# Smaller first pieces of x and of the first weight slab, ten warm-up products, and two forget products a tile

## The chip, the cores and the metric

The kernel runs on one core of a Trainium2 chip. The metric is the time of one execution on the device in microseconds. TensorE (PE) multiplies, ScalarE (ACT) and VectorE (DVE) work on elements, GpSimd (POOL) makes low parts of weights, and SyncE (SP) issues the loads.

## What is computed

The reference is one transformer block followed by a second one of another kind, on 512 tokens of width 1024. The change touches the beginning of the first block:

```
hn = rmsnorm(h, g_mix[l])
proj = hn @ w_in[l]
rq, rk, rv, rg, fq, fk, fv, ff = jnp.split(proj, splits, axis=-1)
...
log_f = jax.nn.log_sigmoid(ff.astype(jnp.float32) + b_forget[l].astype(jnp.float32))
fox = forgetting_attention(fq, fk, fv.reshape(B, T, N_FOX_HEADS, HEAD_DIM), log_f)
```

`ff` has 8 columns, one for each head of the forgetting attention; their sums of logarithms bias its scores. Behind it come retention, the output projection, cross attention to a memory, a gated FFN, and then the second block.

## The kernel before

All activations are feature-major: 8 tiles of 128 features by 512 tokens (`h`, `xh`, `xl`). Every product of a weight with x is made of three products in the float32r type: each operand is split into a high part, which is a rounded copy made by ScalarE (`xh`, `whi`), and a low part, which is what the copy leaves out (`xl`, `wlo`). `three` (L1366) issues high times high, high times low and low times high. The gain `g_mix` is already in `xh` and `xl`; the division by the norm comes after the product.

The weights are a stream of slabs of 1024 rows by 256 columns. SP loads a slab into one of two buffers `raw`, ScalarE makes `whi` (`make_hi`, L408) once TensorE has finished the slab two places before, POOL makes `wlo` in four subtractions (L386), and TensorE does 48 products a slab. The load of slab 2 into the buffer of slab 0 waits until POOL has done the first quarter of slab 1.

Slab 0 is different, since x and weights arrive together. SP's queue is loads in this order: `par`, then four times two tiles of x and their two tiles of slab 0 (L290 to L293), slab 1, the constants, the weights of the forget columns (`wff`, eight columns in a tile of 128, the others zero), tables. For each of the four pieces ScalarE makes two tiles of `xh` and the part of `whi` (L443 to L451), and VectorE two tiles of `xl` and the part of `wlo` (L903 to L915). TensorE waits for a piece in the counter `n["lo"]` (L1449), three steps a piece, and takes its tiles for both outputs in turn, six products a tile. Until the first piece is made it multiplies the parameters with themselves 13 times (L1446).

After slab 0 TensorE makes the forget products: for each tile of x three products of 128 by 512 into the bank `att[0]`, with `wffh` from ScalarE (L454) and `wffl` from VectorE (L917). Then come slab 1, the sum of squares over features (L1462), for which VectorE has added up the squares in `rstd` (`accumulate`), and slab 2. Later VectorE multiplies `att[0]` by the inverse root, adds the bias (L933 to L935), and ScalarE takes exponent and logarithm (L482, L484).

Of the kernel before, what the change touches and what calls it, by code (L numbers as in the profile page):

```python
# [26 lines left out]
P = 128  # L27
# [26 lines left out]
POOL_WINDOWS = (2, 4, 8, 16)  # L54
PAD = 8
# [34 lines left out]
def build(nc, w_slabs, x_t, mem_t, par_d, con_d, wff_d, rope1_d, rope2_d, decay_d, sel_d, rcnt_d, ada_d, c_row, out_t):  # L90
    with ExitStack() as ctx:
# [60 lines left out]
        wffl = rg_sb("wffl", [P, KT, P], 72, F32R)  # L152
# [92 lines left out]
        x_in = [sem(f"x_in{i}") for i in range(4)]  # L245
# [29 lines left out]
        def _(sp):  # L275
# [10 lines left out]
            def load_x(u):  # L286
                sp.dma_start(h[:, 2 * u:2 * u + 2, :], x_v[:, 2 * u:2 * u + 2, :]).then_inc(x_in[u], 16)
# [96 lines left out]
        def _(pool_e):  # L384
# [7 lines left out]
            pool_e.wait_ge(norms["mix"]["lo"], 12)  # L392
# [14 lines left out]
        def _(act):  # L407
# [35 lines left out]
            for u in range(4):  # L443

                act.wait_ge(x_in[u], 32 if u < 3 else 16)
                for k in range(2 * u, 2 * u + 2):
                    nc.scalar.activation(xh[:, k, :], h[:, k, :], ACT.Copy, scale=pcol("g_mix", k)).then_inc(n["hi"], 1)
                if u == 3:
                    act.wait_ge(raw_in[0], 16)
                ks = slice(2 * u, 2 * u + 2)  # L450
                nc.scalar.activation(whi[0][:, ks, :], raw[0][:, ks, :], ACT.Copy).then_inc(n["hi"] if u < 3 else whi_ready, 1)  # L451
# [392 lines left out]
        def _(dve):  # L844
# [57 lines left out]
            for u in range(4):  # L902
                for j in range(2):  # L903
                    k = 2 * u + j
                    dve.wait_ge(n["hi"], 3 * u + j + 1)
# [3 lines left out]
                if u < 3:  # L909
                    dve.wait_ge(n["hi"], 3 * u + 3)  # L910
                else:
                    dve.wait_ge(whi_ready, 1)
                ks = slice(2 * u, 2 * u + 2)
                nc.vector.tensor_tensor(wlo[0][:, ks, :], raw[0][:, ks, :], f(whi[0][:, ks, :]), ALU.subtract  # L914
                                        ).then_inc(n["lo"], 1)  # L915
            dve.wait_ge(ff["hi"], 1)
            nc.vector.tensor_tensor(wffl[:, :, :], wff[:, :, :], f(wffh[:, :, :]), ALU.subtract).then_inc(ff["lo"], 1)  # L917
# [15 lines left out]
            link(nc.vector.tensor_tensor(ftmp[0][:, :], att[0][0:8, :], rstd[0:8, :], ALU.mult))  # L933
# [431 lines left out]
        def _(pe):  # L1365
# [577 lines left out]
```

## Time and profile before

| | us |
|---|---|
| median of three timed runs | 1402.72 |
| the three runs | 1400.03 to 1402.81 |
| the profiled execution | 1399.9 |
| its span, first to last instruction | 1398.1 |
| TensorE busy in it | 1361.8 |
| VectorE, ScalarE, POOL busy | 660.2, 619.4, 613.9 |

The span is that of the profiled execution, and 1.8 us lie around it. A busy TensorE is not one at its peak: matmuls are pipelined, and one that lasts 0.39 us starts 0.23 us after the one before. The pace is therefore read from start to start.

### The profile page before, as it was taken

How to read it: one execution, taken by the hardware profiler on the slowest of the kernel's cores; microseconds unless marked ns; L12 is line 12 of the kernel's file. 1: busy time of each engine (PE TensorE's matmuls, PEld its weight loads, DVE VectorE, ACT ScalarE, POOL GpSimd, SP SyncE). 2: the span in 40 equal slices, each digit the busy share in tenths (PEclk: the TensorE clock that was granted, in tenths of full speed). 3: DMA queues.
4: the chain of work that ended last, by engine and by line, in shares of the span. 5: the costliest groups of instructions: out<-in, count | busy, mean ns of one | idle time of the engine just before them, and what ended most of it. 6: DMA issues, size and time to landing. Idle time of an engine off the chain costs nothing.

```text
span 1398.1 us, 17303 instructions
## 1 busy us (share of the span) xinstructions
PE 1361.8 (97%) x6544; PEld 1095.2 (78%) x6544; DVE 660.2 (47%) x973; ACT 619.4 (44%) x861; POOL 613.9 (44%) x448
## 2 busy tenths in 40 slices
PE   9999999999989999999999999988999999999999
PEld 7877955788876888888888887854878888888887
DVE  5434938355433444344343316588255555554111
ACT  5555228553444443434442123587245545554111
POOL 3444320374430456555564543411325555556453
PEclk9999999999999999999999999999999999999999
DMA  7222212142220244344436433200312222323422
GB/s 267 91 90 94 87 41 81 61 173 99 91 90 1 91 144 141 135 159 141 150 135 260 177 135 105 91 31 30 121 61 90 90 90 92 118 90 135 175 96 90
DMA packets 29055, 155.23 MB, mean 111 GB/s; under 512 B 3024, under 2 KB 4176, under 8 KB 14800
## 3 DMA queue, kind: packets, MB, share of 16 engines
q1 hardware_dynamic: 29008, 154.57, 31.5%
q8 instruction: 34, 0.56, 0.2%
q14 instruction: 13, 0.11, 0.0%
HBM read 152.46 MB, written 2.10 MB: 111 GB/s over the span
## 4 chain that ended last, share of the span: by engine, by line
issue 39%; PE 30%; POOL 26%; DVE 4%; DMA 0%; POOLq 0%; ACT 0%; SPq 0%
POOL wlo L388 26%; PE lin L1368 10%; PE lin L1370 10%; PE lin L1369 10%; DVE small L1026 1%; DVE expd L1037 1%; DMA raw<-w_slabs 0%; PE lin L1571 0%; DVE xl L906 0%; DVE win L1245 0%; DVE small L1030 0%; POOLq L397 0%; DVE wlo L914 0%; PE att L1433 0%; PE att L1439 0%
## 5 line engine op out<-in xcount | busy, mean ns | idle before, releaser
L388 POOL TENSOR_TENSOR wlo<-raw,whi 128x512 fp32r<-128x512 f32 x444 | 613.7, 1413 | 768.8 <-ACT whi L415 508.2
L1368 PE MATMUL lin<-xh,whi 128*128 128x512 f32 x1072 | 420.6, 392 | 4.0 <-POOL wlo L388 3.5
L1370 PE MATMUL lin<-xh,wlo 128*128 128x512 f32 x1072 | 417.6, 390 | 0.0
L1369 PE MATMUL lin<-xl,whi 128*128 128x512 f32 x1072 | 417.4, 389 | 0.0
L415 ACT ACTIVATE whi<-raw 128x2048 fp32r<-128x2048 f32 x66 | 126.6, 1918 | 266.7 <-PE lin L1370 260.4
L1368 PEld LDWEIGHTS lin<-xh,whi 128*128 128x128 f32 x1072 | 201.3, 188 | 52.5 <-issue 5.9
L1370 PEld LDWEIGHTS lin<-xh,wlo 128*128 128x128 f32 x1072 | 201.3, 188 | 42.1
L1369 PEld LDWEIGHTS lin<-xl,whi 128*128 128x128 f32 x1072 | 201.3, 188 | 41.4 <-issue 0.5
L1368 PE MATMUL lin<-fh,whi 128*128 128x512 f32 x352 | 137.1, 390 | 0.0
L1370 PE MATMUL lin<-fh,wlo 128*128 128x512 f32 x352 | 137.0, 389 | 0.0
L1369 PE MATMUL lin<-fl,whi 128*128 128x512 f32 x352 | 137.0, 389 | 0.0
L1368 PEld LDWEIGHTS lin<-fh,whi 128*128 128x128 f32 x352 | 66.1, 188 | 14.0 <-issue 0.3
L1370 PEld LDWEIGHTS lin<-fh,wlo 128*128 128x128 f32 x352 | 66.1, 188 | 13.6
L1369 PEld LDWEIGHTS lin<-fl,whi 128*128 128x128 f32 x352 | 66.1, 188 | 13.6
L1175 DVE CUSTOM_DVE_ANT_0 adar<-adar,c_act 128x1024 f32<-128x1024 f32 x48 | 57.9, 1215 | 38.9 <-DMA adar<-ada 38.6
L1120 DVE SCALAR_TENSOR_TENSOR h<-lin,mod,h 128x512 f32<-128x512 f32 x16 | 11.9, 751 | 118.8 <-PE lin L1370 118.8
L1331 DVE SCALAR_TENSOR_TENSOR tmp<-lin,convp,tmp 128x511 f32<-128x511 f32 x44 | 31.2, 750 | 68.4 <-ACT tmp L829 68.4
L728 ACT ACTIVATE whi<-raw 128x2048 fp32r<-128x2048 f32 x22 | 42.2, 1919 | 40.6 <-PE lin L1370 40.5
L1118 DVE TENSOR_TENSOR h<-lin,h 128x512 f32<-128x512 f32 x24 | 16.4, 691 | 86.5 <-PE lin L1370 86.4
L1184 DVE TENSOR_TENSOR tmp<-lin,rstd 128x512 f32<-128x512 f32 x22 | 15.2, 692 | 83.7 <-PE lin L1370 83.5
L1368 PE MATMUL lin<-xah,whi 128*128 128x512 f32 x128 | 50.6, 395 | 0.0
L1370 PE MATMUL lin<-xah,wlo 128*128 128x512 f32 x128 | 49.9, 390 | 0.0
(320 smaller groups left out, 1925.5 us busy)
## 6 DMA issues: line engine op xcount, KB each, us to landing
raw<-w_slabs SPq DMA_DIRECT2D x111, 1024.0 KB, 4.8
adar<-ada SPq DMA_DIRECT2D x48, 512.0 KB, 5.5
h<-x_t SPq DMA_DIRECT2D x4, 512.0 KB, 6.4
decay<-decay SPq DMA_DIRECT2D x4, 512.0 KB, 7.9
out_t<-h SPq DMA_DIRECT2D x3, 512.0 KB, 8.2
raw<-w_slabs SPq DMA_DIRECT2D x4, 256.0 KB, 7.0
rope<-rope SPq DMA_DIRECT2D x2, 512.0 KB, 7.3
memx<-mem_t SPq DMA_DIRECT2D x1, 1024.0 KB, 5.9
```

What stands on the lines that cost most here:

```text
L388: return nc.gpsimd.tensor_tensor(wlo[s][:, ks, :], raw[s][:, ks, :], f(whi[s][:, ks, :]), ALU.subtract)
L415: nc.scalar.activation(whi[g % 2][:, :, :], raw[g % 2][:, :, :], ACT.Copy).then_inc(whi_ready, 1)
L728: nc.scalar.activation(whi[s][:, :, :], raw[s][:, :, :], ACT.Copy).then_inc(whi_ready, 1)
L1026: last = nc.vector.tensor_reduce(ring(j, "max")[:, e:e + 1], att[n % 4][:, 0:width(j)], AX.X, ALU.max, negate=True)
L1037: nc.vector.tensor_scalar(row, row, ring(j - 1, "inverse")[:, e:e + 1], None, ALU.mult).then_inc(a["norm"], 1)
L1118: ins = nc.vector.tensor_tensor(h[:, k, :], b[:, :], h[:, k, :], ALU.add)
L1175: return nc.vector.tensor_tensor_reduce(adar[s][:, :], adar[s][:, :], c_act[:, :], 1.0, 0.0, ALU.mult, ALU.add, total).then_inc(ada["acc"], 1)
L1184: nc.vector.tensor_tensor(tmp[s][:, :], lin[2 * p][:, :], rstd[:, :], ALU.mult).then_inc(ffn["g"], 1)
L1331: nc.vector.scalar_tensor_tensor(t[:, 1:T], b[:, 0:T - 1], convp[s][:, 4 * j:4 * j + 1], t[:, 1:T], ALU.mult, ALU.add).then_inc(ffn2["tap" ...
L1368: nc.tensor.matmul(out, whi_, xhi_, start=first, stop=False)
L1369: nc.tensor.matmul(out, whi_, xlo_, start=False, stop=False)
L1370: return nc.tensor.matmul(out, wlo_, xhi_, start=False, stop=last)
```

## The change

The list `PIECES` names the pieces of the start: tiles 0 and 1 each alone, then three pairs. SP, ScalarE and VectorE go through this list, and TensorE waits for a piece at each of its tiles (`piece_made`). A piece counts one step for each tile and one for the weights, and the wait of POOL at its first slab goes from 12 to 8 + 5 = 13. There are 10 warm-up products instead of 13.

The low part of the forget weights no longer has a tile of its own: VectorE writes its eight columns into columns 32 to 39 of `wffh`, which were zero. The products `wffh` by `xh` and `wffh` by `xl` then leave high results in rows 0 to 7 of `att[0]` and low ones in rows 32 to 39. VectorE multiplies both by the inverse root and adds them up. Rows 32 to 39 also hold low times low, which was left out before.

```diff
+PIECES = ((0, 1), (1, 2), (2, 4), (4, 6), (6, 8))
...
-            for u in range(4):
-                load_x(u)
-                ks = slice(2 * u, 2 * u + 2)
-                sp.dma_start(raw[0][:, ks, :], w_slabs[0][:, ks, :]).then_inc(x_in[u] if u < 3 else raw_in[0], 16)
+            for u, (lo, hi) in enumerate(PIECES):
+                sp.dma_start(h[:, lo:hi, :], x_v[:, lo:hi, :]).then_inc(x_in[u], 16)
+                sp.dma_start(raw[0][:, lo:hi, :], w_slabs[0][:, lo:hi, :]
+                             ).then_inc(x_in[u] if hi < KT else raw_in[0], 16)
...
-            pool_e.wait_ge(norms["mix"]["lo"], 12)
+            pool_e.wait_ge(norms["mix"]["lo"], KT + len(PIECES))
...
-            nc.vector.tensor_tensor(wffl[:, :, :], wff[:, :, :], f(wffh[:, :, :]), ALU.subtract).then_inc(ff["lo"], 1)
+            nc.vector.tensor_tensor(wffh[:, :, 32:40], wff[:, :, 0:8], f(wffh[:, :, 0:8]), ALU.subtract).then_inc(ff["lo"], 1)
...
-            link(nc.vector.tensor_tensor(ftmp[0][:, :], att[0][0:8, :], rstd[0:8, :], ALU.mult))
+            nc.vector.tensor_tensor(ftmp[0][:, :], att[0][0:8, :], rstd[0:8, :], ALU.mult)
+            link(nc.vector.tensor_tensor(ftmp[1][:, :], att[0][32:40, :], rstd[32:40, :], ALU.mult))
+            link(nc.vector.tensor_tensor(ftmp[0][:, :], ftmp[0][:, :], ftmp[1][:, :], ALU.add))
...
-            for _ in range(13):
+            for _ in range(10):
                 nc.tensor.matmul(att[2][:, 0:COLS], par[:, 0:P], par[:, 0:COLS], start=True, stop=True)
             pe.wait_ge(pair_free, 1)
-            slab_fm(0, 0, ready=lambda k: pe.wait_ge(n["lo"], 3 * (k // 2 + 1))).then_inc(slab_done, 1)
+            def piece_made(k):
+                for u, (lo, hi) in enumerate(PIECES):
+                    if lo <= k < hi:
+                        pe.wait_ge(n["lo"], u + 1 + hi)
+
+            slab_fm(0, 0, ready=piece_made).then_inc(slab_done, 1)
...
             for k in range(KT):
-                mm = three(att[0][:, :], wffh[:, k, :], wffl[:, k, :], xh[:, k, :], xl[:, k, :], k == 0, k == KT - 1)
+                nc.tensor.matmul(att[0][:, :], wffh[:, k, :], xh[:, k, :], start=(k == 0), stop=False)
+                mm = nc.tensor.matmul(att[0][:, :], wffh[:, k, :], xl[:, k, :], start=False, stop=(k == KT - 1))
```

The loops of ScalarE and VectorE over the pieces change in the same way as that of SP.

On VectorE the start of the program and the place of the forget weights stood so before (names with a number are buffers, `wlo_57` is the low part of slab 0):

```order
L906 SCALAR_TENSOR_TENSOR xl<-h,par,xh 128x512 [waits norm_mix_hi,par_in]
L906 SCALAR_TENSOR_TENSOR xl<-h,par,xh 128x512 [waits norm_mix_hi]
L914 TENSOR_TENSOR wlo_57<-raw_53,whi_55 128x512 [waits norm_mix_hi]
...
L917 TENSOR_TENSOR wffl<-wff,wffh 128x1024 [waits ff_hi]
L859 COPY rstd<-tmp_68 128x512 [waits norm_mix_sq]
```

and stand so now:

```order
L902 SCALAR_TENSOR_TENSOR xl<-h,par,xh 128x512 [waits norm_mix_hi,par_in]
L909 TENSOR_TENSOR wlo_57<-raw_53,whi_55 128x256 [waits norm_mix_hi]
L902 SCALAR_TENSOR_TENSOR xl<-h,par,xh 128x512 [waits norm_mix_hi]
L909 TENSOR_TENSOR wlo_57<-raw_53,whi_55 128x256 [waits norm_mix_hi]
L902 SCALAR_TENSOR_TENSOR xl<-h,par,xh 128x512 [waits norm_mix_hi] x2
L909 TENSOR_TENSOR wlo_57<-raw_53,whi_55 128x512 [waits norm_mix_hi]
...
L912 TENSOR_TENSOR wffh<-wff,wffh 128x8x8 [waits ff_hi]
L856 COPY rstd<-tmp_68 128x512 [waits norm_mix_sq]
```

The subtraction for tile 0 of the weights has moved ahead of the second tile of x, and the subtraction of 128x1024 has become one of 8x8 elements a partition.

On TensorE the first rows, the forget products and the first product of slab 1 stood so before (`whi_56` is slab 1):

```order
L1447 MATMUL c_act<-par 128x256 [waits par_in]
L1447 MATMUL c_act<-par 128x256 x12
L1368 MATMUL lin<-xh,whi_55 128x512 [waits norm_mix_lo,pair_free]
L1369 MATMUL lin<-xl,whi_55 128x512
L1370 MATMUL lin<-xh,wlo_57 128x512
...
L1368 MATMUL att<-xh,wffh 128x512 [waits ff_lo]
L1369 MATMUL att<-xl,wffh 128x512
L1370 MATMUL att<-xh,wffl 128x512
...
L1368 MATMUL lin<-xh,whi_56 128x512 [waits pair_free,wlo_ready]
```

and stand so now:

```order
L1444 MATMUL c_act<-par 128x256 [waits par_in]
L1444 MATMUL c_act<-par 128x256 x9
L1365 MATMUL lin<-xh,whi_55 128x512 [waits norm_mix_lo,pair_free]
L1366 MATMUL lin<-xl,whi_55 128x512
L1367 MATMUL lin<-xh,wlo_57 128x512
...
L1455 MATMUL att<-xh,wffh 128x512 [waits ff_lo]
L1456 MATMUL att<-xl,wffh 128x512
...
L1365 MATMUL lin<-xh,whi_56 128x512 [waits pair_free,wlo_ready]
```

Three warm-up products are gone, and of the forget products the third of each tile: rows 51 to 74 of the engine's program were these, 51 to 66 are now. What the first product of each engine waits for is named as before, but the counter stands at less when tile 0 is made.

## Rows read from the trace of the kernel before

**Rows 1.** Page: PE busy, clock in 40 slices; then waits of PE (us, times, longest)
```profile
PE 1361.8 (97%) x6544; PEld 1095.2 (78%) x6544; DVE 660.2 (47%) x973; ACT 619.4 (44%) x861; POOL 613.9 (44%) x448
...
PEclk9999999999999999999999999999999999999999
...
PE lin L1368 <- POOL wlo L388: 4.9, 6, 1.4
```

**Rows 2.** Timeline of PE to 10.6 us (start, us, engine, line, operation); then line 1447
```profile
8.65 1.67 PE L1447 MATMUL c_act<-par 128*128 128x256 f32 x7
10.08 0.47 PE L1368 MATMUL lin<-xh,whi 128*128 128x512 f32 x1
...
L1447 PE MATMUL c_act<-par x26: 379/380/796, 3.0 to 9.9; 128*128 128x256 f32 x26
```

**Rows 3.** Timeline of ACT, then of DVE, to 17 us: the four pieces
```profile
7.08 1.33 ACT L447 ACTIVATE xh<-h,par 128x512 fp32r<-128x512 f32 x2 [2.53 <-DMA raw<-w_slabs]
...
7.92 1.42 DVE L906 SCALAR_TENSOR_TENSOR xl<-h,par,xh 128x512 fp32r<-128x512 f32 x2 [7.92 <-ACT xh L447]
9.25 0.69 DVE L914 TENSOR_TENSOR wlo<-raw,whi 128x512 fp32r<-128x512 f32 x1
...
11.49 0.68 DVE L914 TENSOR_TENSOR wlo<-raw,whi 128x512 fp32r<-128x512 f32 x1
...
13.42 0.69 DVE L914 TENSOR_TENSOR wlo<-raw,whi 128x512 fp32r<-128x512 f32 x1
...
15.35 0.69 DVE L914 TENSOR_TENSOR wlo<-raw,whi 128x512 fp32r<-128x512 f32 x1
```

**Rows 4.** DMA issues at 1.19 and 1.66 us: count, KB, us from issue to landing
```profile
h<-x_t SPq DMA_DIRECT2D x1, 512.0 KB, 4.0
...
raw<-w_slabs SPq DMA_DIRECT2D x1, 256.0 KB, 5.4
```

**Rows 5.** Timeline of PE: forget products, slab 1, sum of squares, slab 2 begin
```profile
21.10 0.39 PE L1368 MATMUL att<-xh,wffh 128*128 128x512 f32 x1
...
26.54 0.39 PE L1368 MATMUL lin<-xh,whi 128*128 128x512 f32 x1
...
37.42 1.02 PE L1462 MATMUL att<-rstd,con 128*128 128x512 f32 x2
...
39.08 0.48 PE L1368 MATMUL lin<-xh,whi 128*128 128x512 f32 x1
```

**Rows 6.** Timeline of ACT, DVE and POOL, 17 to 37 us
```profile
17.80 1.06 ACT L454 ACTIVATE wffh<-wff 128x1024 fp32r<-128x1024 f32 x1
...
26.18 1.92 ACT L415 ACTIVATE whi<-raw 128x2048 fp32r<-128x2048 f32 x1 [5.24 <-DMA raw<-w_slabs]
...
18.89 1.33 DVE L917 TENSOR_TENSOR wffl<-wff,wffh 128x1024 fp32r<-128x1024 f32 x1 [2.85 <-ACT wffh L454]
...
28.64 6.48 DVE L863 TENSOR_TENSOR rstd<-rstd,tmp 128x512 f32<-128x512 f32 x4 [2.87 <-ACT tmp L459]
...
17.84 1.30 POOL L388 TENSOR_TENSOR wlo<-raw,whi 128x512 fp32r<-128x512 f32 x1 [17.39 <-ACT whi L415]
...
19.09 2.27 POOL L388 TENSOR_TENSOR wlo<-raw,whi 128x512 fp32r<-128x512 f32 x1
...
21.32 3.17 POOL L388 TENSOR_TENSOR wlo<-raw,whi 128x512 fp32r<-128x512 f32 x2
...
28.17 6.41 POOL L388 TENSOR_TENSOR wlo<-raw,whi 128x512 fp32r<-128x512 f32 x4 [3.68 <-ACT whi L415]
```

**Rows 7.** Timeline of DVE and ACT: the forget values
```profile
47.78 0.68 DVE L933 TENSOR_TENSOR ftmp<-att,rstd 8x512 f32<-8x512 f32 x1
...
49.00 0.68 DVE L935 SCALAR_TENSOR_TENSOR ftmp<-ftmp 8x512 f32<-8x512 f32 x1
...
55.47 0.63 ACT L482 ACTIVATE ftmp<-ftmp 8x512 f32<-8x512 f32 x1
```

**Rows 8.** Timeline of PE: the first wait after the start
```profile
83.94 0.50 PE L1368 MATMUL lin<-xh,whi 128*128 128x512 f32 x1 [1.05 <-POOL wlo L388]
```

More of the change, by code:

```diff
@@ L151, in build @@
         wffh = rg_sb("wffh", [P, KT, P], 68, F32R)
-        wffl = rg_sb("wffl", [P, KT, P], 72, F32R)
         forget = sb("forget", [8, T], offset=tail)
@@ L244, in build @@
         con_in = sem("con_in")
-        x_in = [sem(f"x_in{i}") for i in range(4)]
+        x_in = [sem(f"x_in{i}") for i in range(len(PIECES))]
         tables_in = sem("tables_in")
@@ L442, in _ @@
             nc.scalar.activation(warm[:, :], pcol("g_mix"), ACT.Sqrt, scale=0.0).then_inc(pair_free, 2)
-            for u in range(4):
-                act.wait_ge(x_in[u], 32 if u < 3 else 16)
-                for k in range(2 * u, 2 * u + 2):
+            for u, (lo, hi) in enumerate(PIECES):
+                act.wait_ge(x_in[u], 32 if hi < KT else 16)
+                for k in range(lo, hi):
                     nc.scalar.activation(xh[:, k, :], h[:, k, :], ACT.Copy, scale=pcol("g_mix", k)).then_inc(n["hi"], 1)
-                if u == 3:
+                if hi == KT:
                     act.wait_ge(raw_in[0], 16)
-                ks = slice(2 * u, 2 * u + 2)
-                nc.scalar.activation(whi[0][:, ks, :], raw[0][:, ks, :], ACT.Copy).then_inc(n["hi"] if u < 3 else whi_ready, 1)
+                nc.scalar.activation(whi[0][:, lo:hi, :], raw[0][:, lo:hi, :], ACT.Copy
+                                     ).then_inc(n["hi"] if hi < KT else whi_ready, 1)
             make_hi(1)
@@ L901, in _ @@
             n = norms["mix"]
[L902 to L905, printed above, removed]
+            for u, (lo, hi) in enumerate(PIECES):
+                for k in range(lo, hi):
+                    dve.wait_ge(n["hi"], u + k + 1)
                     nc.vector.scalar_tensor_tensor(xl[:, k, :], h[:, k, :], pcol("g_mix", k), f(xh[:, k, :]),
                                                    ALU.mult, ALU.subtract).then_inc(n["lo"], 1)
-                if u < 3:
-                    dve.wait_ge(n["hi"], 3 * u + 3)
+                if hi < KT:
+                    dve.wait_ge(n["hi"], u + hi + 1)
                 else:
                     dve.wait_ge(whi_ready, 1)
-                ks = slice(2 * u, 2 * u + 2)
-                nc.vector.tensor_tensor(wlo[0][:, ks, :], raw[0][:, ks, :], f(whi[0][:, ks, :]), ALU.subtract
+                nc.vector.tensor_tensor(wlo[0][:, lo:hi, :], raw[0][:, lo:hi, :], f(whi[0][:, lo:hi, :]), ALU.subtract
                                         ).then_inc(n["lo"], 1)
             dve.wait_ge(ff["hi"], 1)
-            nc.vector.tensor_tensor(wffl[:, :, :], wff[:, :, :], f(wffh[:, :, :]), ALU.subtract).then_inc(ff["lo"], 1)
+            nc.vector.tensor_tensor(wffh[:, :, 32:40], wff[:, :, 0:8], f(wffh[:, :, 0:8]), ALU.subtract).then_inc(ff["lo"], 1)
             for u in range(4):
```

3 lines of the change are left out of this document (1 added, 2 removed).

## The prediction

> **What bounds the kernel now.** I read the head of the page first: PE is busy for 1361.8 of 1398.1 us, and the view of who waited for whom gives the weight products of the whole program 4.9 us of waiting for POOL in 6 waits [rows 1]. The reader is to see that TensorE is the limit almost everywhere, so that a change is worth what it takes from TensorE's own row of work, or from the moment at which that row begins. Everything that the diff touches lies in the first 50 us, so the rest of the reading is the timeline of that stretch, engine by engine.
>
> TensorE starts on warm-up products, 13 of two passes each. The late passes begin every (1.67 - 0.38) / 6 = 0.215 us (seven from 8.65 over 1.67 us, one lasting 0.38), so the last begins at 9.94, and the first product with data begins at 10.08. All 26 fill the 7.05 us from 3.03; at the late pace they would need 5.6, so the first few run slower, and all of that lies in the first ten products [rows 2]. The data were ready at the same moment: the first piece landed, ScalarE started at 7.08, VectorE at 7.92, and the low part of the weights was done at 9.25 + 0.69 = 9.94 [rows 3]. So warm-ups and data both end at 9.94; to start earlier, both must be shortened, and the change does both.
>
> From 10.08 TensorE runs without a gap: forget products begin at 21.10, slab 1 at 26.54, the sum of squares at 37.42, slab 2 at 39.08 [rows 5]. 24 forget products take 5.44 us, 48 of slab 1 take 10.88, thus 0.2267 us each. The first wait behind the start is that at 83.94, for POOL [rows 8].
>
> What could stop an earlier TensorE is not driven by TensorE: low parts of slab 1 on POOL, which end at 21.32 + 3.17 = 24.49, the load of slab 2, which lets ScalarE go on at 26.18, and the sums of squares on VectorE, which end at 28.64 + 6.48 = 35.12 [rows 6]. These three are tied to the DMA queue and not to the products.
>
> **The change part by part.** *Warm-ups.* Three fewer, each two passes of 0.215 us: 1.29 us, so TensorE is free at 10.08 - 1.29 = 8.79 [rows 2]. If half of the pace is what the slow ones had, 1.45 / 0.215 makes 7 slow passes, which stay; the three products taken away are late ones.
>
> *First piece.* Before, x of two tiles landed at 1.19 + 4.0 = 5.19 and its weights at 1.66 + 5.4 = 7.06 [rows 4]. Half of each should land between these, say at 6.0. From ScalarE's start to the first product it was 3.0 us; one tile instead of two saves one xl of 0.67 (1.42 for two that overlap) and half of the 0.69 for wlo, so 2.0 us remain: ready at 8.0, bounds 7.2 and 9.1 [rows 3]. The warm-ups end later, so the first product starts at 8.79, 1.29 us earlier. The second tile lands between 7.1 and 7.9, is ready by 9.9, and is wanted at 8.79 + 6 x 0.2267 = 10.15: no wait.
>
> *Tiles 2 and 3.* Here part of it goes again. They are wanted at 8.79 + 12 x 0.2267 = 11.51, and before were made at 11.49 + 0.68 = 12.17 [rows 3]. The bytes ahead of them are the same. So TensorE waits until 12.28 or later. Two things could make it later by d: two more transfers to issue, and weight rows of 1 KB instead of 2 KB for two tiles. The nearest row is the first weight piece, which landed 1.87 us after the x ahead of it [rows 4]; if the time goes by rows and not by bytes, a second set of 128 rows costs that much again. Bounds 0 and 1.9, and nothing below 0, as no byte is taken away; I take 0.3, near the lower end, because the backlog behind is sorted by bytes. The later pieces come at 14.1 and 16.05, before they are wanted (15.0 and 17.7). 36 products from 12.58 end at 20.74. Of the 1.29 us only 21.10 - 20.74 = 0.36 us are left.
>
> *Forget products.* 16 in place of 24: 8 x 0.2267 = 1.81 us less on TensorE. The 16 that stay use sixteen weight columns of 128 instead of eight; their shape is as before, and with eight in use they already go at the pace of slab 1's full ones [rows 5]. VectorE's wffl of 128x1024 took 1.33 us from 18.89 [rows 6]; 64 elements a partition take a fraction. It waits for ScalarE's wffh at 18.86, so it is there before 20.74. The forget products end at 20.74 + 3.63 = 24.37.
>
> *Slab 1.* TensorE would begin it at 24.37, POOL's low parts are there at 24.49, 0.1 us later TensorE starts: 24.6 if POOL is as before. I expect POOL a little sooner. Its four subtractions took 1.30, 2.27 and twice 1.6 us, the slow one from 19.09, beside wffl [rows 6]; without wffl part of that excess goes. I take 24.5. Gain at this point: 26.54 - 24.5 = 2.0 us.
>
> The row shows one op delayed by about 1.0 us beside a VectorE instruction with two inputs in SBUF. The Trainium skill (SBUF — State Buffer, Who interferes with whom) says that such an instruction and a GpSimd one that reads SBUF exclude each other for a whole instruction, the second waiting for the first. By that rule the wait would vanish with wffl, and the sum would be the cap below, 2.2 us, in place of 1.95 with POOL unchanged.
>
> *The cap.* Slab 1 would end at 37.42 - 2.0 = 35.4. The sum of squares needs VectorE's adds, done at 35.12; they hang on the load of slab 2, issued when POOL's first part is done at 19.1, which the change does not move. TensorE passes with 0.2 us to spare; a gain over 37.42 - 35.23 = 2.2 us is cut there. Low parts of slab 2 are done at 28.17 + 6.41 = 34.58, wanted at 37.1 [rows 5, 6].
>
> *VectorE behind it.* Two more instructions: the product from PSUM (0.68, as L933) and a sum (0.68, as L935) [rows 7], some 1.35 us before the value is handed to ScalarE. That was at 49.00 + 0.68 = 49.68, and ScalarE came for it at 55.47. Shifted by 2.0 and 1.35 the value is there at 49.0, ScalarE at 53.5: hidden by 4 us. Without that cover it would delay ScalarE's later high parts by up to 1.35 us. From 37 us on ScalarE, POOL and the queue each start on what TensorE has finished, so the 2.0 us travel to the end: I found no later wait on the clock of the load queue alone. Nothing else is touched.
>
> **Sum.** Start 0.36, forget 1.81, makes 2.17; POOL's low parts cut it to 2.0. Profiled execution 1399.9 - 2.0 = 1397.9. Of the three timed runs the median is 1402.72 and the fastest 1400.03, so the profiled one was a fast one; against the median the forecast is 1402.72 - 2.0 = 1400.7.
>
> **Rivals.** *(a) POOL released, the cap binds.* Without wffl POOL ends near 24.0, TensorE starts slab 1 when the forget products end, 24.1 to 24.4, and VectorE's sums hold it to 2.2: 1400.5. For it, the 2.27 us beside wffl; against it, d of more than 0.3 hides it.
> *(b) Small pieces come late.* With d between 1.0 and 1.9 the slab ends 0.3 to 1.2 us later than before, and of the 1.81 us of the forget products 1.5 to 0.6 are left: 1401.2 to 1402.1. For it, the 1.87 us between the landings; against it, the later pieces land by bytes. The Trainium skill (DMA: Bandwidth & Descriptors, Bandwidth, under Measured) speaks against cutting transfers up: it wants 1 MB or more in each. If its rule held in this queue, (b) would be the likely case; the pieces of 256 and 512 KB here follow each other without gap.
> *(c) Slower: the clock falls in the new pause.* TensorE now stops between tile 1 and tile 2 for 0.8 us or more, just after warm-ups cut by 1.29 us. The granted clock stands at 0.9 or more of 2.4 GHz in every fortieth of the span [rows 1]. If it fell to 1.2 GHz there, the 36 products left would cost up to 0.2 us more each, +7.2, and the result is +5.2: 1407.9. It decides only if the drop lasts over 10 products. Against it: a pause of 1.05 us at 83.94 [rows 8] is followed by products in a slice whose clock is as high as before.
> *(d) More than 2.8 us.* Slab 1's load lands sooner, POOL's first part with it, and the cap moves as well. The order of bytes speaks against it: 1399.6.
> That the low part does not come out of the same pass is no rival here: the order shows 16 products.
>
> **How the numbers follow.** Forecast 0.60, (a) 0.15, (b) 0.14, (c) 0.04, (d) 0.07. About 0.2% (2.8 us) is what a measurement of this kernel can tell from no change, and the three runs of before lie 2.8 us apart; a true gain of 2.0 can be read as over 2.8 about one time in three. So faster: 0.75 x 0.35 + 0.07 x 0.9 = 0.32; slower 0.05; same 0.63. Range: below, the forecast with runs as fast as 1400.03 were, 1397.8; above, (b) and some spread, 1402.7.
>
> **What would show it.** In the changed profile: the first product with data at 8.8, a pause before tile 2 until 12.3 to 12.6, forget products from 20.4 to 20.8, slab 1 at 24.4 to 24.6, sum of squares at 35.3 to 35.5, slab 2 at 37.0, and the same offset of about 2.0 at the last product. Wrong would be: a first product later than 9.2 (landing), tile 2 after 13 (case b), a clock under 1.00 behind 10 us (case c), POOL's second part still at 2.2 us, or an offset at 40 us that is gone at the end.

## The result and the profile after

| | before | changed |
|---|---|---|
| median, us | 1401.43 (8 runs, 1399.44 to 1402.81) | 1396.80 (8 runs, 1396.14 to 1398.65) |
| span of the profiled execution | 1398.1 | 1394.9 |
| TensorE busy in it | 1361.8 | 1359.2 |
| sum of squares begins (TensorE) | 37.42 | 35.47 |
| mean of all executions timed in this case | 1400.29 (100 runs) | 1397.05 (20 runs) |

The ratio is 0.9976 with a 95% interval of 0.9965 to 0.9988: faster by 0.24% (0.12 to 0.35), or 3.4 us, where 2.0 us were forecast. One kernel's executions differ by several microseconds. Of 100 executions of the kernel before, in four sets, 21 lay between 1397.1 and 1398.5 us, 47 between 1398.7 and 1400.5, and 32 between 1402.4 and 1403.6 (one at 2179 us, an outlier, is left out), and the mean granted clock of the span goes with them: 0.995 to 0.996, 0.993 to 0.995, and mostly 0.990 to 0.991. The clock is on record for 92 of the hundred. That spread is no mere nuisance here; it turns out to be a part of the answer.

The head of the page of the changed kernel:

```profile
span 1394.9 us, 17281 instructions
...
PE 1359.2 (97%) x6530; PEld 1091.9 (78%) x6530; DVE 660.9 (47%) x976; ACT 620.2 (44%) x862; POOL 614.2 (44%) x448
```

TensorE's timeline of the changed kernel, its milestones (start, us, engine, line, operation), answering to [rows 2, 5 and 8]:

```profile
3.06 6.95 PE L1444 MATMUL c_act<-par 128*128 128x256 f32 x20 [3.06 <-DMA par<-par]
9.66 0.58 PE L1365 MATMUL lin<-xh,whi 128*128 128x512 f32 x1
...
12.65 0.50 PE L1365 MATMUL lin<-xh,whi 128*128 128x512 f32 x1
...
20.96 0.39 PE L1455 MATMUL att<-xh,wffh 128*128 128x512 f32 x1
...
24.59 0.39 PE L1365 MATMUL lin<-xh,whi 128*128 128x512 f32 x1
...
35.47 1.02 PE L1465 MATMUL att<-rstd,con 128*128 128x512 f32 x2
...
37.14 0.48 PE L1365 MATMUL lin<-xh,whi 128*128 128x512 f32 x1
...
82.00 0.50 PE L1365 MATMUL lin<-xh,whi 128*128 128x512 f32 x1 [1.05 <-POOL wlo L385]
```

The reader is to see that the offset against before is 1.95 us at the sum of squares (37.42 - 35.47), 1.94 at slab 2 (39.08 - 37.14) and 1.94 at the first wait (83.94 - 82.00), which has kept its length of 1.05 us. So the part that the diff touches gave 1.95 us in this execution. But the whole span is 3.2 us shorter.

Timeline of ScalarE, VectorE and POOL in the same stretch, answering to [rows 3 and 6]:

```profile
4.75 0.72 ACT L444 ACTIVATE xh<-h,par 128x512 fp32r<-128x512 f32 x1 [0.16 <-DMA raw<-w_slabs]
...
7.72 0.72 ACT L444 ACTIVATE xh<-h,par 128x512 fp32r<-128x512 f32 x1 [1.95 <-DMA raw<-w_slabs]
...
9.83 1.34 ACT L444 ACTIVATE xh<-h,par 128x512 fp32r<-128x512 f32 x2 [1.08 <-DMA raw<-w_slabs]
...
11.92 0.68 DVE L909 TENSOR_TENSOR wlo<-raw,whi 128x512 fp32r<-128x512 f32 x1
...
19.36 0.34 DVE L912 TENSOR_TENSOR wffh<-wff,wffh 128x64 fp32r<-128x64 f32 x1 [2.87 <-ACT wffh L451]
...
28.27 6.47 DVE L860 TENSOR_TENSOR rstd<-rstd,tmp 128x512 f32<-128x512 f32 x4 [2.99 <-ACT tmp L456]
...
18.31 5.69 POOL L385 TENSOR_TENSOR wlo<-raw,whi 128x512 fp32r<-128x512 f32 x4 [17.86 <-ACT whi L412]
```

The first piece was there for ScalarE at 4.75, the second only at 7.72, tiles 2 and 3 at 9.83, and their weights' low part at 11.92 + 0.68 = 12.60, where TensorE took them at 12.65. POOL's low parts of slab 1 took 5.69 us instead of 6.66 and were done at 24.00; TensorE came at 24.59 from its own work. The adds ended at 28.27 + 6.47 = 34.74 and held nobody.

**Where the rest is.** Followed on ScalarE, whose instructions are the same in both kernels from 21 us on, the offset (changed minus before, so that a minus is a gain) stays at -1.95 until the end of the forgetting attention, is +0.65 at 254, -0.9 at 416, -2.1 at 860, -3.2 at 1036 us, and stays there. Its jumps of more than half a microsecond all lie in the attention stages and the token norms. The windows of TensorE with the granted clock (PEclk) show why, first before, then changed (columns: stretch, us, PE busy and instructions, clock, DMA share, GB/s):

```profile
246.90:253.60 6.70, 4.40 (x31) 1.00 0.01 2
412.20:415.50 3.30, 3.30 (x17) 0.50 0.74 303
849.10:855.80 6.70, 6.70 (x19) 0.50 0.88 307
954.90:958.20 3.30, 3.26 (x11) 0.50 0.67 204
1026.60:1029.90 3.30, 3.30 (x11) 0.50 0.00 0
```

```profile
246.90:253.60 6.70, 5.51 (x20) 0.50 0.01 2
407.30:410.60 3.30, 2.79 (x12) 0.50 0.00 0
849.10:855.80 6.70, 5.95 (x22) 1.00 0.72 263
926.10:929.40 3.30, 3.30 (x16) 0.50 0.00 0
1025.10:1028.40 3.30, 3.30 (x10) 0.50 0.00 0
```

TensorE ran at half of full speed, thus at 1.2 GHz, for 17.1 us in sum between 35 and 1390 us in either execution, but over different work: before in the second half of the cross attention and for 6.8 us of the first token norm, changed for 6.8 us at the end of the forgetting attention. The DMA columns tell nothing of it. Which of the two patterns costs more is not a matter of the diff's code, unless its shift in time sets the pattern. That is the first question for the experiments, and the second is what the early part is worth on the average of many executions.

### The profile page after: what moved, and what is told of

The parts are those of the page before. It is cut to its first block, busy times and chain, and to the rows that moved or that the text cites. A ratio compares the mean times of both kernels' runs of the same rounds, so it can differ in the third digit from the quotient of the medians.

```text
span 1394.9 us, 17281 instructions
## 1 busy us (share of the span) xinstructions
PE 1359.2 (97%) x6530; PEld 1091.9 (78%) x6530; DVE 660.9 (47%) x976; ACT 620.2 (44%) x862; POOL 614.2 (44%) x448
## 4 chain that ended last, share of the span: by engine, by line
issue 39%; PE 30%; POOL 26%; DVE 4%; DMA 0%; POOLq 0%; SPq 0%; ACT 0%
POOL wlo L385 26%; PE lin L1365 10%; PE lin L1366 10%; PE lin L1367 10%; DVE small L1023 1%; DVE expd L1034 1%; DMA raw<-w_slabs 0%; PE lin L1574 0%; PE c_act L1421 0%; DVE xl L902 0%; DVE win L1242 0%; DVE small L1027 0%; POOLq L394 0%; PE att L1436 0%; DVE wlo L909 0%
```

## Experiments

The theories as stated ahead of the first runs were Shift (a fixed offset early, the remainder from low stretches), Fixed (all of the gain tied to the edit) and Start (the surplus made at the start). For each run the table gives the milestones of its profile, all low stretches (those in which the granted clock is at half) in sum between 35 and 1390 us, and the span behind the sum of squares, which takes the early part out. The column "quick pace" is the moment at which the trace's record of the granted clock begins to give 2.4 GHz; the windows give 1.00 for the time ahead of it too, but the warm-up passes there are 0.43 us apart instead of 0.215. The mean difference is against the kernel before in the same set, with its standard error.

| kernel | quick pace | first product | tile 2 | slab 1 | sum of squares | low, us | span behind | mean difference |
|---|---|---|---|---|---|---|---|---|
| before | 5.94 | 10.08 | 12.94 | 26.54 | 37.42 | 17.1 | 1360.7 | |
| before_b | 6.77 | 10.35 | 13.30 | 26.90 | 37.78 | 17.1 | 1359.6 | |
| before_c | 6.48 | 10.56 | 13.41 | 27.01 | 37.89 | 10.2 | 1357.9 | |
| changed | 7.89 | 9.66 | 12.65 | 24.59 | 35.47 | 17.1 | 1359.4 | -4.3 ± 0.6 |
| again | 7.43 | 9.43 | 12.37 | 24.16 | 35.05 | 17.1 | 1359.5 | -3.5 ± 0.5 |
| forget_only | 6.19 | 10.29 | 13.12 | 24.90 | 35.99 | 23.9 | 1362.3 | -2.8 ± 0.5 |
| pieces_only | 6.36 | 8.94 | 12.76 | 26.94 | 37.82 | 13.7 | 1359.0 | -0.6 ± 0.7 |
| idle_third | 7.25 | 9.35 | 12.31 | 25.91 | 36.79 | 17.1 | 1359.4 | -1.4 ± 0.6 |
| warm10 | 6.41 | 10.11 | 12.93 | 26.53 | 37.41 | 17.1 | 1359.5 | -1.1 ± 0.6 |
| merged_pairs10 | 5.97 | 10.88 | 13.69 | 25.47 | 36.35 | 17.1 | 1359.9 | -1.9 ± 0.7 |
| after_warm13 | 6.62 | 10.33 | 13.28 | 25.06 | 35.94 | 17.1 | 1359.6 | -1.8 ± 0.6 |
| fill_fox | 7.83 | 9.63 | 12.56 | 24.44 | 35.37 | 13.7 | 1359.6 | -3.1 ± 0.5 |
| fill_two | 6.76 | 9.09 | 12.50 | 24.46 | 35.34 | 23.9 | 1363.6 | -2.8 ± 0.6 |
| fill_all | 8.28 | 9.85 | 13.14 | 25.08 | 35.96 | 3.4 | 1358.9 | -3.6 ± 0.4 |

### The parts one by one

**forget_only.** The changed kernel with the pairs and 13 warm-ups of before:

```diff
-PIECES = ((0, 1), (1, 2), (2, 4), (4, 6), (6, 8))
+PIECES = ((0, 2), (2, 4), (4, 6), (6, 8))
...
-            for _ in range(10):
+            for _ in range(13):
```

> The forget part alone: two products a tile, low part in columns 32 to 39, with the four pairs and 13 warm-up products of before. Three theories are compared in all four runs. Shift: the change moves TensorE's work behind 35 us by a fixed amount, and what the total moves beyond that comes from stretches at the lower clock that fall on other work when the phase is another. Fixed: all of the total's gain is tied to the edit, in each part its share. Start: the gain beyond 1.95 us comes from the start of the program. Here slab 0 should start and end as before (10.1 and 21.1 us), slab 1 begin at 24.6 to 24.7, a shift of 1.85 us at the sum of squares in all theories. Total: Shift says 0.5 to 3.5 us less, with a scatter of 1 us or more between executions and low stretches at other places than before; Fixed says 2.5 to 3 us less (1.8 of 1.95 parts of 3.3); Start says 1.8 less.

Measured: median 1397.17, ratio 0.9980 (0.9969 to 0.9991), mean difference -2.8 ± 0.5 us. From the first forget product at 21.28 to slab 1 it took 3.62 us instead of 5.44: the 1.81 us are there. Slab 1 began at 24.90 and not at 24.6 to 24.7, and the shift at the sum of squares was 1.43 us and not 1.85. The adds of VectorE, behind a late slab 2, and TensorE's sum of squares (timeline of each):

```profile
29.35 6.49 DVE L860 TENSOR_TENSOR rstd<-rstd,tmp 128x512 f32<-128x512 f32 x4 [4.22 <-ACT tmp L456]
```

```profile
35.99 1.10 PE L1465 MATMUL att<-rstd,con 128*128 128x512 f32 x2
```

The adds ended at 35.84, TensorE's last product of slab 1 had begun at 35.56, and the next began 0.43 us later instead of 0.23. So the cap of the prediction did bind here, by 0.2 us. The mean is also in reach of Fixed, and 1.8 is two standard errors off, so the total alone decides nothing. The profile does: this execution had 23.9 us at half clock, and its span behind the sum of squares is 1362.3 us, 1.6 us more than before's, with the same work in it.

**pieces_only.** The pieces and the 10 warm-ups, with `wffl` and three forget products as before:

```diff
-                nc.tensor.matmul(att[0][:, :], wffh[:, k, :], xh[:, k, :], start=(k == 0), stop=False)
-                mm = nc.tensor.matmul(att[0][:, :], wffh[:, k, :], xl[:, k, :], start=False, stop=(k == KT - 1))
+                mm = three(att[0][:, :], wffh[:, k, :], wffl[:, k, :], xh[:, k, :], xl[:, k, :], k == 0, k == KT - 1)
```

> The first pieces of one tile and 10 warm-up products alone; forget products, three a tile, as before. Tile 2 should again be taken at 12.6 us, slab 0 end some 0.15 us earlier than before and slab 1 begin at about 26.4, so the shift at the sum of squares is 0.15 us. Shift: total within 1.5 us of before, whichever sign. Fixed: 0.2 to 0.4 us less. Start: 1.2 to 1.5 us less, as all of the surplus would lie here.

Measured: median 1398.71, ratio 1.0003 (0.9991 to 1.0014), mean difference -0.6 ± 0.7 us. Tile 2 came at 12.76, as expected, but slab 1 at 26.94 and not at 26.4. VectorE and TensorE of this run, timeline:

```profile
19.98 1.33 DVE L913 TENSOR_TENSOR wffl<-wff,wffh 128x1024 fp32r<-128x1024 f32 x1 [2.85 <-ACT wffh L452]
```

```profile
21.37 0.50 PE L1364 MATMUL att<-xh,wffh 128*128 128x512 f32 x1
```

`wffl` was ready at 21.31 and TensorE took the first forget product at 21.37: the load of slab 1 had landed late, and ScalarE's copies and with them this subtraction of 1.33 us fell on the path. In the changed kernel the subtraction takes 0.34 us, so the diff also removes a step that lies bare in such an execution.

**idle_third.** The changed kernel with a third forget product a tile that nobody reads:

```diff
                 nc.tensor.matmul(att[0][:, :], wffh[:, k, :], xh[:, k, :], start=(k == 0), stop=False)
+                nc.tensor.matmul(att[3], wffh[:, k, :], xh[:, k, :], start=True, stop=True)
```

> The changed kernel with a third product for each tile of the forget products, into a bank that nobody reads: the 1.81 us of TensorE time put back and nothing else. Slab 1 should begin at 24.59 + 1.81 = 26.4 and the shift against before at the sum of squares be 0.15 us. Shift: the total lies with that of the kernel before, 1399 to 1403. Fixed, with the surplus tied to VectorE's and POOL's part of the edit: the surplus of 1.3 us stays, so 1399 minus 1.3, 1398 to 1399.

Measured: median 1398.31, ratio 0.9995 (0.9983 to 1.0007), mean 1399.2. Slab 1 began at 25.91 and not at 26.4, since TensorE came to the forget products at 20.47 and not at 20.96. Against the 20 executions of the changed kernel it is 2.1 ± 0.6 us slower, for 1.81 us of products put back: within the error, the forget products are worth their own duration. POOL's low parts stayed at 5.69 us, as `wffl` was not put back. Against the kernel before it keeps a mean gain of 1.4 ± 0.6 us, which belongs to the start and to chance together.

**again.** The changed kernel unaltered.

> The changed kernel once more, unaltered, for a second profile. In all theories the early milestones are the same to 0.1 us: sum of squares at 35.4 to 35.5 us, if the data of tile 2 land as before. Shift: the low stretches of the clock in the attention stages lie at other places or have other lengths than in the first profile, and the offsets of later milestones between the two profiles jump by 0.5 us or more just there. Fixed: no jumps, the two profiles agree within 0.2 us from 35 us to the end.

Measured: median 1396.82, ratio 0.9977 (0.9965 to 0.9988). The result repeats. The early milestones did not agree to 0.1 us: 35.05 instead of 35.47, since tiles 2 and 3 reached ScalarE at 8.80 instead of 9.83. And the low stretches did not move: 6.8 us from 246.4, then 406.8, 925.6 and 1024.6, as in the first profile. So this run gave no sign for Shift; two executions can share a pattern of low stretches.

**before_b and before_c.** The kernel before unaltered, for two more profiles.

> The kernel before, unaltered, for a second profile. Late clock: the first product begins at the moment at which the warm-up passes take their quick pace / 2 + 7.1 us, or when the first pair is made, whichever is later; with a moment of 5.9 that was 10.08, and a later one, up to 7.9 seen so far, gives up to 11.0 and moves slab 1 with it, 26.5 to 27.5. Fixed start (rival): 10.1 and 26.5 again. Low stretches of the clock elsewhere than in the first profile, and a time near one of 1398, 1399.5 and 1402.7.

> The kernel before, unaltered, for a third profile; the same expectations: first product between 10.1 and 11.0 by the moment of the clock, slab 1 between 26.5 and 27.5, against 10.1 and 26.5 for a fixed start. If the time is near 1402.7, the low stretches are longer in sum than the 17.1 us of the first profile.

Measured: 1399.13 and 1397.59 us. These are the runs that settle the first question. before_b has the pattern of the changed kernel's profile: 6.8 us at half clock from 249.1, then 3.4 us each from 409.5, 928.4 and 1027.4. It is thus the fair partner for it. ScalarE's last copy of weights, first in before_b, then in the changed kernel:

```profile
1375.18 1.92 ACT L415 ACTIVATE whi<-raw 128x2048 fp32r<-128x2048 f32 x1 [8.96 <-PE lin L1370]
```

```profile
1372.71 1.92 ACT L412 ACTIVATE whi<-raw 128x2048 fp32r<-128x2048 f32 x1 [8.96 <-PE lin L1367]
```

The two are 2.31 us apart at the sum of squares (37.78 and 35.47), 2.47 at this copy, and 2.5 in the whole span (1397.4 and 1394.9). Where the low stretches fall on the same work, the shift of the start reaches the end, and nearly nothing is added. Windows of TensorE in before_c:

```profile
246.90:253.60 6.70, 3.92 (x26) 1.00 0.00 0
407.30:410.60 3.30, 1.67 (x12) 1.00 0.00 0
849.60:852.90 3.30, 3.30 (x11) 0.50 1.05 385
952.10:955.30 3.20, 3.20 (x10) 0.50 0.53 141
1023.70:1027.00 3.30, 3.30 (x11) 0.50 0.00 0
```

The same code that was at half clock for 17.1 us was so for 10.2 us here, at full clock in both attention stages, and its span behind the sum of squares is 1357.9 us instead of 1360.7. A difference of 2.8 us without any edit is as large as the whole effect in question. In the table the span behind the sum of squares goes with the low time: 1357.9 for 10.2 us, 1359.0 for 13.7, 1359.4 to 1360.7 for 17.1, and 1362.3 for 23.9 (the kernels without fills). What is left of the 3.2 us between the first two profiles, 1.3 us, is inside this.

Both also show what the start does. First product at 10.35 and 10.56, slab 1 at 26.90 and 27.01: the profiled execution of before, with 10.08 and 26.54, was an early one.

### The start

Warm-up rows (timeline) of before, of before_c with its first product, and of pieces_only with its own:

```profile
3.03 7.30 PE L1447 MATMUL c_act<-par 128*128 128x256 f32 x26 [3.03 <-DMA par<-par]
```

```profile
3.04 7.56 PE L1447 MATMUL c_act<-par 128*128 128x256 f32 x26 [3.04 <-DMA par<-par]
10.56 0.47 PE L1368 MATMUL lin<-xh,whi 128*128 128x512 f32 x1
```

```profile
3.14 6.16 PE L1443 MATMUL c_act<-par 128*128 128x256 f32 x20 [3.14 <-DMA par<-par]
8.94 0.58 PE L1364 MATMUL lin<-xh,whi 128*128 128x512 f32 x1
```

20 passes took 6.95 us in the changed kernel's profile (above) and 6.16 in that of pieces_only, from the same code. Where no data were awaited, the first product began at half the moment of the quick pace plus 7.1 us for 13 warm-ups (10.08 and 10.29 for 5.94 and 6.19) and plus 5.7 for 10 (8.94, 9.35, 9.43, 9.66 for 6.36, 7.25, 7.43, 7.89). That is what the two paces give: a microsecond more at 0.43 us a pass instead of 0.215 puts the end off by half a microsecond. before_c began later than that, at 10.56 instead of 10.3, because the first pair reached ScalarE at 7.56.

**warm10.** The kernel before with 10 warm-ups.

```diff
-            for _ in range(13):
+            for _ in range(10):
```

> The kernel before with 10 warm-up products instead of 13 and nothing else. In six profiles the warm-up passes keep their slow pace until a moment that differs from one execution to the next, 5.9 to 7.9 us; the first product with data began at that moment / 2 + 7.1 us with 13 warm-ups and + 5.7 with 10, where no data were waited for. Late clock (theory): 13 warm-ups make TensorE late when the moment is late (11.0 us for 7.9), 10 do not (9.7, then the data of the first pair at 9.9 to 10.1 decide). Expected: first product at 9.9 to 10.2 us whatever the moment, slab 1 at 26.4 to 26.7, and the mean over executions 0.5 to 1.0 us under that of before. Fixed warm-up time (rival, as in the prediction): warm-ups and data end together in before, so nothing is gained, 0 to 0.1 us.

Measured: median 1398.51, ratio 0.9987 (0.9976 to 0.9998), mean difference -1.1 ± 0.6 us. The first product waited for data:

```profile
3.06 6.22 PE L1447 MATMUL c_act<-par 128*128 128x256 f32 x20 [3.06 <-DMA par<-par]
10.11 0.47 PE L1368 MATMUL lin<-xh,whi 128*128 128x512 f32 x1 [0.83 <-DVE wlo L914]
```

This is what was expected for a quick pace at 6.41, where 13 warm-ups would have ended at 10.3. In the mean the fewer warm-ups are worth about 1 us, with an error that reaches nearly to zero, where the rival said 0.1 at most.

**merged_pairs10.** The changed kernel with the four pairs.

```diff
-PIECES = ((0, 1), (1, 2), (2, 4), (4, 6), (6, 8))
+PIECES = ((0, 2), (2, 4), (4, 6), (6, 8))
```

> The changed kernel with its four pairs back: 10 warm-ups and the shorter forget products, but no piece of one tile. Tile 2 is made at 12.2 us in pairs too, so if the split is idle (theory) the first product begins at 9.9 to 10.2, tile 2 at 12.7 to 12.9, slab 1 at 24.4 to 24.7, and the total is that of the changed kernel within 0.3 us in the mean. If the split carries the start's gain (rival), it is 0.7 to 1.0 us above the changed kernel.

Measured: median 1397.49, ratio 0.9985 (0.9974 to 0.9997), mean difference -1.9 ± 0.7 us.

```profile
3.04 6.01 PE L1444 MATMUL c_act<-par 128*128 128x256 f32 x20 [3.04 <-DMA par<-par]
10.88 0.47 PE L1365 MATMUL lin<-xh,whi 128*128 128x512 f32 x1 [1.82 <-DVE wlo L909]
```

The mean is 1.2 us above that of the changed kernel, where the theory said 0.3 at most and the rival 0.7 to 1.0. Here the theory fell: TensorE was done with the warm-ups early and sat idle for 1.82 us, because the first pair reached ScalarE only at 7.88. Tile 2 came at 13.69. In the seven profiles with split pieces and 10 warm-ups (changed, again, idle_third, pieces_only and the three with fills, below) tile 2 came at 12.31 to 12.76 six times and at 13.14 once, in fill_all, where tiles 2 and 3 reached ScalarE only at 10.31; in the six with pairs it came at 12.93 to 13.69. The split is not idle. It makes the data of tiles 2 and 3 neither earlier nor later: ScalarE took them at 9.57 us in the mean of the six profiles with pairs and at 9.56 in that of the eight with split pieces. But it lets TensorE do 12 products while a late landing is awaited.

**after_warm13.** The changed kernel with 13 warm-ups.

> The changed kernel with 13 warm-ups again. Late clock: the first product begins at the moment of the clock / 2 + 7.1, that is 10.1 to 11.3, tile 2 at 12.8 to 14.0 instead of 12.3 to 12.65, and the mean is 0.4 to 1.0 us above the changed kernel. Fixed warm-up time: first product at 10.1 always, tile 2 at 12.8, 0.2 to 0.3 us above.

Measured: median 1397.46, ratio 0.9986 (0.9974 to 0.9998), mean difference -1.8 ± 0.6 us, and 0.7 us above the changed kernel in the median, 1.3 in the mean, where 0.4 to 1.0 were expected. First product at 10.33, tile 2 at 13.28: warm-ups, not data, set both. So either half of the start's change alone seems to be worth less than the two together; the errors of the means do not allow a firm number.

**All kernels at the same clock.** Every execution has its mean granted clock on record beside its time, and much of the scatter goes away when the two are read together. A straight line through 184 executions, 92 of before and 92 of the seven other kernels without fills, gives 0.85 us for each 0.001 of mean clock. At the same clock the kernels then lie so far from before (an estimate from these runs, which takes one slope for all kernels and every low stretch to cost the same wherever it falls):

| kernel | at the same clock, us |
|---|---|
| changed (20 executions) | -2.5 ± 0.2 |
| merged_pairs10 | -2.1 ± 0.2 |
| forget_only | -1.9 ± 0.2 |
| after_warm13 | -1.7 ± 0.2 |
| idle_third | -1.0 ± 0.2 |
| pieces_only | -0.7 ± 0.2 |
| warm10 | -0.5 ± 0.2 |

forget_only and pieces_only, which share out the diff between them, add up to 2.6, the whole to 2.5. idle_third lies 1.5 ± 0.3 above the changed kernel, for 1.81 us of products.

### Do pauses of TensorE bring the low stretches?

**fill_fox.** Three products that nobody reads, in the three pauses at the end of the forgetting attention:

```diff
+                            if fill and j == steps + 1:
+                                nc.tensor.matmul(att[0][:, :], ident, con[:, 0:T], start=True, stop=True)
                             pe.wait_ge(a["norm"], n + 1)
...
+                if fill:
+                    nc.tensor.matmul(att[0][:, :], ident, con[:, 0:T], start=True, stop=True)
                 for part in range(parts):
```

> The changed kernel with three products that nobody reads in the three pauses of TensorE at the end of the forgetting attention (1.33, 0.80 and 0.69 us before 251 us), each 0.85 us at the full clock. In two profiles of the changed kernel the clock is at half for 6.8 us from 246.4 and 246.8 on, and 16 products there take 4.1 us. If the low stretch follows from the pauses (theory): it is gone or moved in this profile, the 16 products take 2.1 to 2.4 us, and the total is 1 to 3 us less in executions that had it; the mean falls by 0.5 to 2 us. Rival: the low stretch does not depend on what TensorE does there, so it stays and the three products add 0.3 to 1.0 us.

Measured: median 1396.82, ratio 0.9976 (0.9966 to 0.9986), as the changed kernel. The last product of the stage with values in the changed kernel, and the same with the first row of the cross attention that waits in fill_fox (timeline of TensorE):

```profile
250.06 4.13 PE L1574 MATMUL lin<-probt,vf 128*64 128x512 f32 x16 [0.69 <-ACT probt L572]
```

```profile
250.06 2.37 PE L1578 MATMUL lin<-probt,vf 128*64 128x512 f32 x16
...
409.52 0.77 PE L1540 MATMUL att<-kxh,qxh 128*128 128x256 f32 x2 [1.50 <-ACT expd L579]
```

The stage ran at the full clock, its 16 passes took 2.37 instead of 4.13 us, and at 254 us the kernel was 1.8 us ahead. Then the cross attention was at half clock for 6.8 us instead of 3.4 and gave 2 us back. The local expectation held, the total did not move. That the fills kept the clock here is not shown by this profile alone: five profiles without them (before, before_c, pieces_only, idle_third, after_warm13) had the full clock there too.

**fill_two.** Two more such products at the beginning of the cross attention:

```diff
+                if j < 2:
+                    nc.tensor.matmul(lin[2][:, :], ident, con[:, 0:T], start=True, stop=True)
```

> The changed kernel with the three unread products at the end of the forgetting attention and two more at the beginning of the cross attention, where TensorE pauses for 0.99 and 1.5 us. With the first three alone the forgetting attention ended 1.7 us earlier and the cross attention gave 2 us back, its low stretch being 6.8 us instead of 3.4. If pauses bring the low stretches (theory), both stages are at the full clock in this profile, the cross attention loses no more than 1 us to the fills, and the mean is 1 to 3 us under that of the changed kernel. Rival: a low stretch saved in one place comes back in the next, so the mean stays within 0.5 us.

Measured: median 1396.38, ratio 0.9978 (0.9969 to 0.9986). In the profiled execution the fills did not keep the clock: 6.8 us at half from 406.1, as well as 3.4 us at 208 and 6.8 at 849.9, 23.9 us in sum, a span of 1398.9. The theory in its simple form fell: pauses filled in a stage did not keep its clock up in every execution. This one had the lowest mean clock of the twelve, 0.991; the others had 0.994 to 0.999.

**fill_all.** A second warm product ahead of each token norm as well:

```diff
-                keep_clock(1)
+                keep_clock(2)
                 for t in range(TT):
```

> As the two fills, with a second warm product ahead of each of the two token norms (846 and 1021 us), each 0.85 us at the full clock before a pause of 0.9 and 0.5 us. Theory: the low stretches at 849 to 853 and at 1025 go, in which six products took 3.6 instead of 2.6 us; the mean falls by 0.5 to 2 us more. Rival: the warm products cost what they take, 0.3 to 0.8 us in sum, and the stretches stay.

Measured: median 1395.68 (1395.22 to 1398.34), ratio 0.9975 (0.9966 to 0.9984). Windows of TensorE:

```profile
246.90:253.60 6.70, 6.70 (x36) 1.00 0.01 2
405.00:412.00 7.00, 5.97 (x38) 1.00 0.10 19
848.00:851.30 3.30, 3.30 (x11) 0.50 0.97 338
926.10:929.40 3.30, 2.65 (x20) 1.00 0.00 0
1025.10:1028.40 3.30, 3.30 (x14) 1.00 0.00 0
```

One low stretch of 3.4 us is left. But the span behind the sum of squares, 1358.9, is only 0.5 us less than the changed kernel's: the fills cost part of what the clock gives back. The mean granted clock of the executions, which the single profiles cannot show, says that the fills do act: 0.998 over the 12 of fill_all, from 0.996 to 1.000, against 0.994 over the 20 of the changed kernel, from 0.991 to 0.996. At the slope above that is worth 3.3 us, an estimate, and 0.9 ± 0.4 was seen in the means. The median is 1.1 us under that of the changed kernel (1396.80), the interval of its ratio covers the other's. It may be the better kernel; this case cannot tell them apart.

## Why the prediction was right and where it was wrong

**The early sum was right in its result, partly by luck.** Forecast were tile 2 at 12.58, slab 1 at 24.5, the sum of squares at 35.4, slab 2 at 37.0 and the first wait at 82: measured 12.65, 24.59, 35.47, 37.14 and 82.00. The forget products took 3.63 us, and idle_third put 1.81 us of them back and saw 2.1 ± 0.6 return. VectorE's value was ready at 49.15 and ScalarE came at 53.52, forecast 49.0 and 53.5. The extra wait d for small pieces, chosen as 0.3 us out of 0 to 1.9, was 0.37 in this execution, which was luck: the weights of tile 2 were made at 12.60 here and at 11.58 in the profile of again, earlier than the 12.17 of before, so that "nothing below 0" does not hold. Over the profiles d is the scatter of the landings and not a cost of small pieces.

**Its reasons were right in part.** "I expect POOL a little sooner": it was sooner by 0.97 us in each of the profiles with the small subtraction and by nothing in pieces_only and warm10, 6.66 us. Rival (a) had that right, and the rule of the Trainium skill behind it (SBUF — State Buffer, Who interferes with whom) agrees with this pair of numbers, though neither run tells a lock from a slower pace. The cut at 24.6 was thus no cut, and the cap did not bind in the changed kernel's profile either: TensorE came 0.7 us after the adds. In forget_only it did, by 0.2 us. The two errors hid each other: TensorE was to be done with the forget products at 24.37 and was so only at 24.59, since tile 2 came 0.07 us late and the 36 products behind it took 8.31 us instead of 8.16.

**The step that failed at the start: "1.45 / 0.215 makes 7 slow passes, which stay".** TensorE was to be free at 8.79 and was so at 9.66, then 9.43. In the changed kernel's profile 11 passes went at the slow pace, where 7 were to stay. The sign "a first product later than 9.2 (landing)" thus appeared, but with the warm-ups as its cause and not the landing. The number of slow passes is not a constant of the kernel. It follows from the moment at which the clock rises, 5.94 to 8.28 us in 14 profiles, and the profiled execution of before had the earliest of all. From one profile I took "So warm-ups and data both end at 9.94" as a property of the kernel; it was one of that execution. In two further profiles before began slab 0 at 10.35 and 10.56. With their mean the sum of squares of before begins at (37.42 + 37.78 + 37.89) / 3 = 37.70, that of the changed kernel at (35.47 + 35.05) / 2 = 35.26: 2.4 us, not 2.0, where the other three kernels with the same start (35.37, 35.34, 35.96) would make it 2.3.

**The step that failed behind it: "the 2.0 us travel to the end: I found no later wait on the clock of the load queue alone", and with it "the same offset of about 2.0 at the last product".** No such wait showed, and between before_b and the changed kernel, with their like patterns, the shift does travel to the end. But the granted clock falls in the attention stages and the norms, at places and for lengths that differ between executions. I read the clock in fortieths of the span, where a stretch of 3.4 us is a tenth of a slice and the digit stays 9. Such falls moved before by 2.8 us between two profiles, and the 1.3 of the 3.2 us between the two profiled ones that lie behind the sum of squares are inside it.

**The total.** Measured were 3.4 us by the ratio and 3.2 in the means of all runs, forecast 2.0; the outcome "within 0.2%" had 0.63 and "faster" 0.32; the point value of 0.24% is on the side of "faster", and its interval of 0.12 to 0.35% covers both. About 2.3 us are the shift. The rest, about 1 us with an error of 0.4, goes for the most part with the clock: the mean granted clock was 0.9942 in the changed kernel's 20 executions and 0.9935 in the 92 of before, and 2 of the 20, against 27 of the 92, were at 0.991 or less. Read at the same clock the change is worth 2.5 ± 0.2 us, which leaves 0.7 for the clock. So of the theories, Shift holds, with a shift of 2.3 to 2.5 us instead of 1.95. Start was right in that before's start is later in the mean than in its first profile, but its 1.2 to 1.5 us for pieces_only were 0.6 ± 0.7, 0.7 at the same clock. Fixed wanted more than 2.5 us for forget_only, where 1.9 at the same clock is the edit's own 1.8. Whether the shift itself makes the long pattern rarer or 20 executions are too few stays open; idle_third and pieces_only, shifted by less, had 4 and 5 of 12 in their upper group. The absolute time, 1396.8, lies under the range's lower end of 1397.8; the ratio applied to the 1402.72 of then gives 1399.4, inside. The median of three runs had fallen into the upper group: 1400.3 is the mean of a hundred.

**Rivals.** (a), POOL released: yes, and the cap bound only in forget_only. (b), late small pieces: no, and tile 2 came at 12.3 to 12.8 in six profiles and at 13.1 in one. What the Trainium skill advises on size (DMA: Bandwidth & Descriptors, Bandwidth, under Measured) did not decide here: the first piece of 256 and 128 KB was used at 4.57 to 5.71 us, the pair at 7.1 to 7.9. (c), the clock falls in the new pause: no pause to speak of, the last product of tile 1 began at 12.39 and tile 2 at 12.65. Its sign, a clock under 1.00 behind 10 us, did appear, but 200 us later and in before too: without fills, the falls lie in stages in which TensorE had just paused for 0.5 to 1.8 us at a time. (d), more than 2.8 us because the cap moves: the size came, the mechanism did not.

## What to carry to other kernels

Where two executions of one kernel differ by as much as an edit is to bring, profile the unaltered kernel two or three times before its numbers are called its own, and look at the granted clock in windows as short as its dips. Split the span at the last milestone that the edit can reach: what lies ahead of it is the edit, what lies behind is the scatter. Put the removed work back as idle work (here a third product that nobody reads) to price a part without touching the rest. Where the mean granted clock of every execution is on record, compare kernels at the same clock.

## What the runs showed of the hardware

- In one kernel, with no edit, TensorE's granted clock was at 1.2 GHz for 10.2 us of one execution and 17.1 us of two others; the single stretches between 35 and 1390 us lasted 3.4 or 6.8 us, in all 14 profiles. They began in the attention stages and the token norms, at 208, 246 to 249, 406 to 412, 847 to 853, 926 to 928, 952 to 956 and 1024 to 1027 us, and in no projection or feed-forward part. In the kernels without fills, 6.8 us more at the low clock went with 1.5 to 2.9 us more of time behind the sum of squares.
- The warm-up passes were 0.43 us apart until a moment between 5.9 and 8.3 us, which differed between executions of the same code (5.94, 6.77 and 6.48 in three profiles of before), and 0.215 behind it.
- With unread products in the pauses the clock was at full speed at the end of the forgetting attention in all three profiles (16 passes in 2.37 us instead of 4.13), but so it was in five of eleven without. It was not in the cross attention of fill_two. Over 12 executions each, the mean granted clock was 0.996 with fills in one or two stages and 0.998 with those at the token norms as well, against 0.994 without.
- GpSimd's four subtractions took 6.66 us beside a VectorE subtraction of 1024 elements a partition and 5.69 beside one of 64.
- The first transfers land with a spread of 0.8 to 1.6 us between executions: ScalarE took the first pair at 7.08 to 7.88 us, a first piece of one tile at 4.57 to 5.71, and tiles 2 and 3 at 8.80 to 10.31.
